# Moving the modulation sums of a two-layer block forward in VectorE's order

**Profile.** The page is one execution under the profiler, slowest core; times in us unless marked ns, Lnnn a source line. Parts: engine busy times, 40 slices in busy tenths (PEclk is TensorE's granted clock), DMA queues, the critical chain, the costliest instruction groups (busy, mean ns, idle before and its releaser), DMA issues.

```text
span 1239.9 us, 19788 instructions
## 1 busy us (share of the span) xinstructions
PE 1172.8 (95%) x8054; PEld 1065.9 (86%) x8054; DVE 911.4 (74%) x1205; ACT 616.4 (50%) x814; POOL 58.0 (5%) x61
## 2 busy tenths in 40 slices
PE   3999999999999999999999998998989998999996
PEld 3978989999988888999999987887889996888885
DVE  6879798887778967756567479887984758656555
ACT  3753354444465436444444343568895734444441
POOL 1016000000000510000000000000000000000000
PEclk8899999999999999999999998999999999999998
DMA  9835467778765426555575532347864464455540
GB/s 380 357 151 204 178 234 296 279 265 307 262 230 204 170 69 220 199 173 197 173 262 204 170 136 103 109 163 238 257 221 137 167 241 170 165 178 201 186 152 34
DMA packets 44059, 249.35 MB, mean 201 GB/s; under 512 B 4352, under 2 KB 12672, under 8 KB 15952
## 3 DMA queue, kind: packets, MB, share of 16 engines
q1 hardware_dynamic: 43568, 246.19, 55.6%
q0 software_dynamic: 416, 2.11, 0.4%
HBM read 247.17 MB, written 1.11 MB: 200 GB/s over the span
## 4 chain that ended last, share of the span: by engine, by line
PE 78%; DVE 12%; ACT 5%; DMA 2%; issue 2%; SPq 0%; POOL 0%; DVEq 0%; ACTq 0%; POOLq 0%
PE bank L422 16%; PE bank L423 15%; PE bank L424 15%; PE bank L779 14%; PE bank L782 7%; PE bank L862 2%; DVE ring_w L417 2%; DMA raw<-in_panels 2%; DVE arena L2077 2%; PE bank L903 1%; ACT mixf L1896 1%; PE bank L761 1%; ACT mixf L1897 1%; PE bank L1683 1%; ACT w_hi L412 1%
## 5 line engine op out<-in xcount | busy, mean ns | idle before, releaser
L417 DVE TENSOR_TENSOR ring_w<-raw,w_hi 128x2048 fp32r<-128x2048 f32 x170 | 390.6, 2301 | 149.1 <-ACT w_hi L412 148.7
L412 ACT ACTIVATE w_hi<-raw 128x2048 fp32r<-128x2048 f32 x170 | 324.1, 1910 | 163.2 <-PE bank L424 152.7
L422 PE MATMUL bank<-act,w_hi 128*128 128x256 f32 x792 | 233.5, 295 | 6.0 <-DVE act L1180 2.7
L423 PE MATMUL bank<-act,w_hi 128*128 128x256 f32 x792 | 227.9, 288 | 0.0
L424 PE MATMUL bank<-act,ring_w 128*128 128x256 f32 x792 | 227.6, 287 | 0.0
L779 PE MATMUL bank<-act,w_hi 128*128 128x512 f32 x736 | 185.0, 393 | 0.2 <-DVE act L2214 0.2
L422 PEld LDWEIGHTS bank<-act,w_hi 128*128 128x128 f32 x792 | 155.7, 197 | 14.7 <-issue 12.3
L422 PE MATMUL bank<-ff_hi,w_hi 128*128 128x256 f32 (+1 forms) x560 | 157.7, 282 | 1.0 <-issue 1.0
L423 PE MATMUL bank<-ff_lo,w_hi 128*128 128x256 f32 (+1 forms) x560 | 158.2, 282 | 0.0
L424 PE MATMUL bank<-ff_hi,ring_w 128*128 128x256 f32 (+1 forms) x560 | 158.2, 282 | 0.0
L779 PEld LDWEIGHTS bank<-act,w_hi 128*128 128x128 f32 x736 | 134.0, 190 | 25.3 <-issue 0.6
(11 more groups left out here) (339 smaller groups left out, 1838.4 us busy)
## 6 DMA issues: line engine op xcount, KB each, us to landing
raw<-in_panels SPq DMA_DIRECT2D x170, 1024.0 KB, 4.9
arena<-in_modw SPq DMA_DIRECT2D x44, 1024.0 KB, 7.2
mixf<-dscr SPq DMA_DIRECT2D x8, 512.0 KB, 5.0
arena<-dscr SPq DMA_DIRECT2D x8, 512.0 KB, 5.1
mixf<-in_modw SPq DMA_DIRECT2D x2, 1024.0 KB, 16.4
act_flat<-in_modw SPq DMA_DIRECT2D x2, 1024.0 KB, 20.1
mixf<-dscr SPq DMA_DIRECT2D x8, 256.0 KB, 5.8
arena<-dscr SPq DMA_DIRECT2D x8, 256.0 KB, 6.2
```

Of the source, the lines that this page charges most:

```text
L412: nc.scalar.activation(w_hi[slot(k)][:, :], w_raw(m, k), ACT.Copy).then_inc(hi_done, 1)
L417: nc.vector.tensor_tensor(w_lo(m, k), w_raw(m, k), w_hi[slot(k)][:, :].bitcast(F32), ALU.subtract).then_inc(lo_done, 1)
L422: nc.tensor.matmul(o, wh, xh, start=start, stop=False, skip_group_check=skip)
L423: nc.tensor.matmul(o, wh, xl, start=False, stop=False, skip_group_check=skip)
```

**Old kernel.**

| | us |
|---|---|
| time before, median of 3 runs (1237.72 to 1239.32) | 1238.05 |
| the profiled execution: its own time | 1241.7 |
| its span in the profile | 1239.9 |
| TensorE (PE) busy | 1172.8 (95%) |
| VectorE (DVE) busy | 911.4 (74%) |
| ScalarE (ACT) busy | 616.4 (50%) |
| VectorE's passes of the modulation sums, L1147, the group of 88: busy | 106.0 |
| of the chain that ended last: PE, DVE, ACT, DMA | 78%, 12%, 5%, 2% |

**Reference program.**

```python
c_act = jax.nn.silu(c)
for l in range(DEPTH):                       # DEPTH = 2
    mod = c_act @ w_mod[l] + b_mod[l]
    x = hybrid_layer(x, mod, ...)

def hybrid_layer(x, mod, ...):
    shift1, scale1, gate1, shift2, scale2, gate2 = jnp.split(mod[:, None, :], 6, axis=-1)
    h = rms_norm(x, norm1) * (1.0 + scale1) + shift1
    proj = h @ w_in
    ...
    mix = jnp.concatenate([y_pool, y_nsa], axis=-1) @ w_out
    x = x + gate1 * mix
    h2 = rms_norm(x, norm2) * (1.0 + scale2) + shift2
    ff = jnp.square(jax.nn.relu(h2 @ w_ff1)) @ w_ff2
    return x + gate2 * ff
```

**Modification.** The turns 3 to 11 of the modulation sums move to earlier places in VectorE's order: turn 3 goes ahead of `rotated(0)`, 4 to 7 take the places that 3 to 6 had, turn 8 comes between `mixed(1)` and the low parts of the pooling mixer (`mix_lo`, line 1354), turn 9 between `weigh(4)` and `weigh(5)`, turn 10 takes the place of 7, and turn 11 comes between `weigh(7)` and `mixed(3)`. None is left behind `mixed(3)`. The split of panel 13 goes into the updates of `x` in layer 0 as well. In SyncE's queue the loads of units 18 and 19 (`gate_mod(10)`, `gate_mod(11)`) stand ahead of the panels 14 and 15.

```diff
--- before.py
+++ after.py
@@ -377,10 +377,10 @@
             gate_mod(7)
             gate_mod(8)
             gate_mod(9)
+            gate_mod(10)
+            gate_mod(11)
             load(sp, m, 14)
             load(sp, m, 15)
-            gate_mod(10)
-            gate_mod(11)
             load(sp, m, 16)
             load(sp, m, 17)
             load_mod(sp, l, 20)
@@ -1294,6 +1294,7 @@
             link(nc.vector.reciprocal(ce, ce))
             nc.vector.tensor_tensor(hs[:, :, :, 0:15], bank[6][:, 0:60].rearrange("p (v g n) -> p v g n", v=2, g=2),
                                     ce.rearrange("p (v g n) -> p v g n", v=2, g=2), ALU.mult).then_inc(cmp_s, 1)
+            mod(3)
             if l == 0:
                 dve.wait_ge(cst_more, 16)
             rotated(0)
@@ -1332,9 +1333,9 @@
             rotated(2, (1,))
             maxima(0, (6,))
             stack(1)
-            mod(3)
+            mod(4)
             split_lo(dve, m, 8)
-            mod(4)
+            mod(5)
             split_lo(dve, m, 9)
             maxima(1, range(7))
             split_lo(dve, m, 10)
@@ -1342,12 +1343,13 @@
             weigh(1)
             if l == 0:
                 dve_modc(dve, modc_ready, 3 * l + 2, 16, lc[:, LC_BM:LC_BM + 8], 12)
-            mod(5)
+            mod(6)
             weigh(2)
             weigh(3)
             mixed(0)
-            mod(6)
+            mod(7)
             mixed(1)
+            mod(8)
             for g in range(4):
 
                 dve.wait_ge(pool_his, 4 * l + g // 2 * 2 + 2)
@@ -1356,15 +1358,15 @@
                 if g % 2:
                     last.then_inc(gfree[g // 2], 1)
             weigh(4)
+            mod(9)
             weigh(5)
             split_lo(dve, m, 11)
             weigh(6)
-            mod(7)
+            mod(10)
             mixed(2)
             weigh(7)
+            mod(11)
             mixed(3)
-            mod(8)
-            mod(9)
             for kc in range(KC):
                 if kc % 4 == 0:
                     dve.wait_ge(out_rows, 2 * l + kc // 4 + 1)
@@ -1375,14 +1377,10 @@
                 if kc == 1:
                     split_lo(dve, m, 12)
                 if kc == 3:
-                    mod(10)
-                    mod(11)
+                    split_lo(dve, m, 13)
                     if l:
-                        split_lo(dve, m, 13)
                         for n in range(3):
                             dve_square_sum(dve, 2 * l + 1, n, 3 + n + 1)
-            if l == 0:
-                split_lo(dve, m, 13)
             dve_modc(dve, modc_ready, 3 * l + 3, 24, lc[:, LC_BM + 8:LC_BM + 24], MOD_PANELS * l + 20)
             link(nc.vector.scalar_tensor_tensor(gcol[:, KC:2 * KC], modc[:, 32:40], 1.0, lc[:, LC_N2:LC_N2 + KC], ALU.add, ALU.mult))
             dve_norm(dve, 2 * l + 1, KC, 24)
```

**Estimate beforehand.** TensorE was taken to set the end: 1.7 us of wait at turn 8, less 1.38 us at the second norm and 1.7 us of clock, gave -1.4 us, so 1236.7 us, between 1234.3 and 1239.6 us.

**After the run.** Change in run time: +0.39%.

The changed kernel is slower: 1244.07 us (median of 22 runs, 1236.12 to 1249.11) against 1238.75 us (22 runs, 1236.48 to 1241.73) for the kernel before. The ratio is 1.0039, with a 95% interval of 1.0026 to 1.0053, so about 4.8 us (the medians lie 5.3 us apart); that is small, but clear of the noise. The forecast was 1236.7 us, between 1234.3 and 1239.6 us. The changed kernel also spreads more widely: its fastest run had a mean granted clock of 0.987 and its slowest two 0.976 and 0.972.

A forecast was written before the change was run, and what follows sets the result against it.

The forecast's parts named there:

- The wait at turn 8: Layer 0, before the pooling mixer's low parts: two VectorE passes, less its idle time, start TensorE about 1.7 us later.
- The clock behind that wait: Layer 0, after turn 8's longer pause: no term in the sum; a fall costing 1.7 us only in the slower end.
- the slower end: Norm gain fails, turn 8's delay is paid, clock falls once more: 1238.05 + 1.7 + 1.7 = 1241.4 us; chance of slower 0.08.
- The gain at the second norm: Layer 0, norm sums to first feed-forward product: with VectorE's sums done earlier, like layer 1, 1.38 us less.
- The clock gained at the norm: Layer 0, after the second norm's pause: the shorter pause spares the fall of the granted clock, 1.7 us gained.
- The other moved turns and loads: Layer 1 and turns 9 to 11: nothing expected; those turns fall into other VectorE pauses, their loads can land in time.
- the early turn: Layer 1: its early turn falls into a pause of VectorE, so nothing was expected there.

**Why the prediction was wrong.**

**The main cause of the outcome.** One modulation sum, turn 8, was put between two VectorE operations of layer 0, the second of which TensorE waits for. This lengthened a pause of TensorE from 0.98 to 2.55 us, and behind it the granted clock fell from 2.4 to 1.2 GHz for about 17 us. In the profiled execution the work up to the first update of `x` took 30.45 us in place of 22.75 us, 7.7 us more. With that one sum moved back behind the operation the kernel took 1239.40 us (ratio 1.0001 to before); with one sum put there in the kernel before, and nothing else, 1246.95 us (ratio 1.0059); and with the wait kept but its pause filled with products that nobody reads, 1240.01 us (ratio 1.0005) for 1244.07 us (ratio 1.0039) unfilled.

**The sum, term by term.** The forecast added 1.7 us of wait at turn 8, nothing for the clock behind it, a gain of 1.38 us at the second norm and a gain of 1.7 us by a clock that would not fall there. The profiled executions show 1.57 us, 7.7 us, a gain of 0.08 us and no gain, so a loss of 9.2 us. Their spans differ by only 5.4 us: the changed kernel was 2.1 us ahead when it came to turn 8 and caught up 1.4 us later, mainly because the kernel before had a low clock elsewhere in its profiled execution (0.61 over 82 to 86 us, 0.91 over 340 to 360 us). With one sum moved in the kernel before, neither of these falls is in the trace; so they seem to come and go between executions, which one trace of each kernel cannot show.

**The wait at turn 8: right.** The prediction said that TensorE would start about 1.7 us later there, from two passes of 1.22 us each, about 2.3 us together, less 0.63 us of idle time of VectorE. It was 1.57 us (2.55 - 0.98).

**The clock behind that wait: left out of the sum, and mis-sized where it stood.** The sum of the forecast put it at nothing and gave no reason; the fall stood only in the sentence on the slower end, at 1.7 us, the price read from the norm of layer 0. That price is one of a short stretch, 4 us at 0.52 and 0.63 of full speed. Here the low level lasted from about 128 to 145 us and cost 7.7 us. The error was to carry a price from one place to another: what a fall costs depends on how long the low level lasts in the work that follows, and that has to be taken from a stretch with the same work. The Trainium skill's page "TensorE: Matmul & The Clock Gate" (section "Terms") puts the penalty at the time spent below full rate times one minus the ratio of the granted to the full rate. An estimate by it is 17 x 0.5 = 8.5 us, and the trace shows 7.7 us, so it roughly agrees, but only once the length is known. The median moved by 5.3 us, less than the 9.2 us that the profiled execution lost in these places; the changed kernel's runs range from 1236 to 1249 us, and those with a higher mean granted clock are on the whole the faster ones. The same page of the Trainium skill (section "What's actually happening") calls the number of slow products at a kernel's start run-variable for one kernel. Whether the fall behind turn 8 varies in the same way, and how often it stays away, is open, since there is one trace of each kernel.

**The gain at the second norm, 1.38 us: wrong.** The prediction held VectorE's late sums to be the reason why layer 0 needs 6.46 us from its norm sums to the feed-forward part and layer 1 only 5.08 us. In the kernel before, these sums did end last, but only 0.08 us after TensorE's own norm sums would have let the norm begin (4.77 against 4.69 us from the first of these): in the changed kernel, with no sum left there and VectorE waiting 3.91 us for TensorE, the way still takes 6.38 us. The profile before had said so: layer 0 has 16 norm-sum products that last 3.62 us back to back, layer 1 has 10 that last 2.32 us, and 3.62 - 2.32 = 1.30 us is nearly the whole difference of 1.38 us. With three additions of layer 0 moved from TensorE to VectorE in the changed kernel, so that TensorE has 10 products there too, the way shrank to 5.09 us. VectorE did its sums late, but TensorE was busy with its own meanwhile, and the norm needs the end of both.

**The clock gained at the norm, 1.7 us: wrong.** It hung on the step above. The clock fell there again, to 0.57 and 0.58 over two stretches of 2 us, which cost 0.43 x 2 + 0.42 x 2 = 1.7 us, as much as before; and with the way at 5.09 us it fell too, to 0.50. A pause of 2.75 to 2.9 us ahead of the feed-forward part was followed by a fall in layer 0 in five of six traces (0.50 to 0.57 in the lowest stretch of 2 us), and in layer 1 in one of six; the longest of these pauses, 2.89 us, was followed by none. So its length does not decide alone.

**The other moved turns and loads: right, as far as the runs can tell.** The prediction gave nothing for layer 1, for the early turn and for the later ones, whose loads could land in time. With all of them moved and only turn 8 back, the kernel took as long as before, within 0.14%, or some 1.7 us.

**What to carry to other kernels.**

Before moving work of a helper engine into an idle stretch, find which later operation of that engine TensorE waits for, and let the moved work stand behind it, not ahead. Count a longer pause of TensorE not by its own length but by the granted clock that may follow it, over the work that stands behind; here, in the profiled execution, 1.57 us more of pause cost 7.7 us in slow work. And before a gap between two layers is put down to the engine named in the wait, compare what TensorE itself did in that gap: counts and durations of its own instructions may hold the whole difference.

**What was not expected of the hardware.**

TensorE is shown busy for all of 130 to 145 us behind the long pause, and yet its granted clock stayed at 0.50 to about 145 us; behind the pause at the norm, of 2.76 us, it was back at 1.00 by 176 us, some 3 us after the work had resumed at 172.81 us. So being busy in the profile was not enough to end the low level soon. What differs in the work (65-column products and output products there, 512-column products here) is told by the rows, but whether any of it holds the clock down was not tried.
